# Two value chunks of the second unit moved beside its heads, key scaling moved to ScalarE, and a new table of expert rows per stage

## Chip, cores and metric

One core of a Trainium2 chip runs the whole program in one launch. Its engines are TensorE (PE: matmuls, with PEld its weight loads), VectorE (DVE), ScalarE (ACT), GpSimd (POOL, which issues the gathers) and SyncE (SP, which issues the plain loads); 16 DMA engines move the data. The metric is the device time of one execution in microseconds, as a median of several runs. A profiled execution gives the trace, with the clock granted to TensorE in each stretch (1.00 stands for its upper level of 2.4 GHz; its lower level is 1.2 GHz).

## What is computed

Two layers over 512 tokens of width 2048 in float32, each a token mixer beside a cross attention to 256 memory tokens, an output projection, a layer norm, a PEER expert layer and a second layer norm. Layer 0 mixes by gated DeltaNet, layer 1 by stick-breaking attention.

```python
for i in range(DEPTH):                      # DEPTH = 2
    if i % 2 == 0:
        q, k, v, z, b, a, qm = split(x @ gdn_w_in)
        mix = gated_deltanet(q, k, v, z, b, a, ...)   # q, k, v pass a causal convolution of width 4, then silu
    else:
        q, k, v, qm = split(x @ sb_w_in)
        mix = stick_breaking(q, k, v)
    mem_o = memory_attention(qm, mem, mem_w_kv[i])
    x = layer_norm(ALPHA * x + concat(mix, mem_o) @ w_out[i])
    x = layer_norm(ALPHA * x + peer(x, ...))

def peer(x, ...):                           # 16384 experts, 32 chosen per token
    expert, gate = two_stage_top_k(x @ w_q, sub_keys)
    h = einsum('td,ted->te', x, u_tab[expert])        # the "dots"
    return einsum('te,ted->td', gelu(h) * gate, v_tab[expert])   # the "values"
```

DeltaNet solves, per head and chunk of 64 tokens, a unit lower triangular system with right sides `v * beta` and `k * beta * exp(gcum)`; the last state update takes `k * exp(glast - gcum)`. The last two are two scaled copies of the keys, made from one transposed key block per head pair.

## The kernel before

**Units.** The work is cut into four units of 256 tokens: units 0 and 1 are the two halves of layer 0, units 2 and 3 those of layer 1. TensorE runs each unit through the same stages: projection (eight chunks of 256 output features, each 64 matmuls, L730), heads, memory attention, output projection, and queries with their scores ("back"). All engines synchronise by semaphores, and each runs its instructions in the order in which they are written.

**Fills.** Other projections (the gate z, the memory queries qm) are not run as a stage but in 32 pieces each, put between the beats of the heads (15 beats per pair of heads, four pairs; L803). TARGETS holds how many pieces are done by each beat: in unit 1 five fills (160 pieces) lie beside the 60 beats and the sixth beside the memory attention. In the trace a piece shows as two matmuls.

**Convolution.** In units 0 and 1 ScalarE evicts each projection chunk (L1220), VectorE convolves it (a history copy at L1600, one multiply L1608 and three multiply-adds L1610, each for two blocks), and ScalarE applies silu (L1269). Chunks 0 and 1 are queries, 2 and 3 keys, 4 to 7 values, two heads each. L1639 normalises queries and keys.

**Heads.** For a pair of heads (`delta_heads`) TensorE turns keys and values by matmul (banks "ktok" L851 and "vtok" L855); VectorE writes the two scaled copies of the keys, Kp (L1655) and Kd (L1659), four 128x128 pieces each, and ScalarE the values times beta (L1344). VectorE then makes kbT and qgT (L1665, L1667), which TensorE waits for (L883); ScalarE makes the decays (L1338, then the exponential L1350, for which VectorE waits at L1671). Five levels of inversion follow, each two rounds between TensorE (P at L906, TPU at L915 and L917) and VectorE (subtraction L1699, mask L1687).

**Experts.** The PEER layer of unit u-1 is worked off by VectorE during unit u: 64 slots, each a dot (L1964, one gathered row of U per token, 1 MB) and a value (L1988, one of V). POOL issues the gathers in this order (L678) into rings of three buffers. In this text a "row" is one dot or one value. Where rows stand in VectorE's stream is set by a planner when the program is built: ROWS_IN gives for each unit how many shares of the rows each stage gets; every planned matmul group has a weight, and before VectorE handles the group it works off the rows due. HELD_FROM is the step from which rows are held until the unit's first scores; the rest lie in and behind the routing (the top-k on VectorE, whose last result, idx L1949, lets the gathers of the next unit start). Unit 3's own experts form the tail: its values run on TensorE (L1160).

## Time and profile before

| | us |
|---|---|
| median of 3 runs | 2707.29 (2705.08 to 2708.77) |
| profiled execution, its own time | 2701.75 |
| span from its first to its last instruction | 2699.8 |
| TensorE busy | 2317.4 (86%) |
| VectorE busy | 1661.0 (62%) |
| ScalarE busy | 570.4 (21%) |
| unit 0, unit 1, unit 2, unit 3, tail (by the trace) | to 592, 596 to 1294, 1294 to 1814, 1814 to 2294, 2294 to 2700 |

The rows below come from these views. A window row holds start and end of a stretch, its length, the busy time of PE, PEld, DVE, ACT and POOL with the instruction counts, the granted TensorE clock, the busy share of the 16 DMA engines and GB/s. A timeline row holds start, duration, engine, line, operation and, in brackets, the idle time before it and what ended it. A row of the waits view says which engine, at which line, waited for what: total, times, longest. A row of the groups view holds the busy time and mean ns, then the idle time before the instructions and what ended it.

### The profile page before, as it was taken

To read this page: it belongs to the slowest core of one execution; us is meant where nothing else is said; L and a number is where in the kernel's file an instruction comes from. 1 tells how busy PE (TensorE), PEld (TensorE's weight loads), DVE (VectorE), ACT (ScalarE), POOL (GpSimd) and SP (SyncE) were. 2 spreads that over 40 slices of the span, in tenths; PEclk is the share of its full clock that TensorE was granted. 3 is DMA by queue.
4 is the path that set the end of the run, shared out by engine and by line. 5 is a ranking of instruction groups with operands and counts; after the bars stand their busy time and mean duration, and the time that the engine had idled before them with its cause. 6 is when DMAs were issued, how large, how long until landed. Compare 5 with 4: busy or idle time off the path is not lost. (4 is left out here: it accounts for less than half of the span.)

```text
span 2699.8 us, 28717 instructions
## 1 busy us (share of the span) xinstructions
PE 2317.4 (86%) x11556; PEld 1918.0 (71%) x11556; DVE 1661.0 (62%) x2386; ACT 570.4 (21%) x1060; POOL 752.7 (28%) x553
## 2 busy tenths in 40 slices
PE   7999999999878878899999748859999888077788
PEld 6888887898766767788788637858888678033233
DVE  1233331257788884678557777787677768875552
ACT  1332221122422222031104310320343111010101
POOL 1000000002433221422234433213354332554441
PEclk9999999999988878899999869979999899589998
DMA  4431124467877675988899989879999998899996
GB/s 175 151 119 63 63 86 173 178 230 285 357 297 281 254 263 215 423 324 334 336 403 390 408 339 406 327 281 369 381 394 393 370 408 316 354 369 422 383 422 226
DMA packets 95475, 807.75 MB, mean 299 GB/s; under 512 B 10544, under 2 KB 10608, under 8 KB 11760
## 3 DMA queue, kind: packets, MB, share of 16 engines
q0 software_dynamic: 73728, 536.90, 50.1%
q1 hardware_dynamic: 21616, 269.01, 25.3%
q8 instruction: 93, 1.52, 0.2%
q14 instruction: 38, 0.31, 0.0%
HBM read 797.48 MB, written 8.39 MB: 298 GB/s over the span
## 5 line engine op out<-in xcount | busy, mean ns | idle before, releaser
L1964 DVE CUSTOM_DVE_ANT_0 UR<-UR,X 128x2048 f32<-128x2048 f32 x256 | 588.2, 2298 | 197.5 <-DMA UR<-in_peer_u,idx 190.1
L678 POOL DMA_INDIRECT VR<-in_peer_v,idx x256 | 377.4, 1474 | 1084.0 <-DVE VR L1988 882.3
L678 POOL DMA_INDIRECT UR<-in_peer_u,idx x256 | 364.4, 1423 | 819.3 <-DVE idx L1949 588.8
L1988 DVE SCALAR_TENSOR_TENSOR VR<-VR,coef 128x2048 f32<-128x2048 f32 x186 | 436.9, 2349 | 99.0 <-DMA VR<-in_peer_v,idx 96.2
L1160 PE MATMUL acc<-VR,diag 128*128 128x512 f32 x512 | 246.6, 633 | 123.9 <-ACT diag L1519 69.0
L1160 PEld LDWEIGHTS acc<-VR,diag 128*128 128x128 f32 x512 | 99.7, 202 | 266.0 <-issue 166.1
L803 PE MATMUL acc<-XT,W 128*128 128x256 f32 x1024 | 266.5, 407 | 0.0
L738 PE MATMUL banks<-W,MIX 128*128 128x256 f32 x1032 | 235.3, 391 | 23.5 <-DMA W<-in_out_chunks 17.1
L730 PE MATMUL banks<-XT,W 128*128 128x256 f32 x1152 | 253.1, 381 | 0.0
L730 PEld LDWEIGHTS banks<-XT,W 128*128 128x128 f32 x1152 | 219.8, 191 | 32.9 <-issue 3.2
L738 PEld LDWEIGHTS banks<-W,MIX 128*128 128x128 f32 x1032 | 202.0, 197 | 56.2 <-issue 27.4
L803 PEld LDWEIGHTS acc<-XT,W 128*128 128x128 f32 x1024 | 199.5, 204 | 37.0 <-issue 9.7
L730 PE MATMUL acc<-XT,W 128*128 128x256 f32 x896 | 203.2, 390 | 8.5 <-ACT XT L1241 8.5
L730 PEld LDWEIGHTS acc<-XT,W 128*128 128x128 f32 x896 | 174.8, 196 | 36.0 <-issue 11.2
L1115 PE MATMUL banks<-XT,W 128*128 128x128 f32 x1344 | 157.0, 279 | 14.0 <-DMA W<-in_query_chunks 13.6
L1115 PEld LDWEIGHTS banks<-XT,W 128*128 128x128 f32 x1344 | 155.0, 196 | 15.8 <-issue 15.0
L738 PE MATMUL acc<-W,MIX 128*128 128x256 f32 x504 | 115.9, 392 | 11.0 <-DMA W<-in_out_chunks 6.3
L738 PEld LDWEIGHTS acc<-W,MIX 128*128 128x128 f32 x504 | 99.0, 197 | 27.2 <-issue 13.1
L801 PE MATMUL acc<-W,XT 128*128 128x256 f32 x512 | 114.1, 379 | 0.0
L801 PEld LDWEIGHTS acc<-W,XT 128*128 128x128 f32 x512 | 96.6, 190 | 12.7
L1220 ACT ACTIVATE MIX<-banks 128x256 f32<-128x256 f32 x95 | 36.3, 383 | 277.8 <-PE banks L906 127.9
L1115 PE MATMUL acc<-XT,W 128*128 128x128 f32 x704 | 83.8, 282 | 4.7 <-DMA W<-in_query_chunks 4.4
(347 smaller groups left out, 2726.9 us busy)
## 6 DMA issues: line engine op xcount, KB each, us to landing
W<-in_gdn_chunks SPq DMA_DIRECT2D x28, 2048.0 KB, 8.7
W<-in_sb_chunks SPq DMA_DIRECT2D x28, 2048.0 KB, 11.8
W<-in_out_chunks SPq DMA_DIRECT2D x32, 1536.0 KB, 10.1
W<-in_query_chunks SPq DMA_DIRECT2D x24, 2048.0 KB, 9.3
W<-in_kv_chunks SPq DMA_DIRECT2D x8, 2048.0 KB, 8.9
X<-in_x SPq DMA_DIRECT2D x3, 2048.0 KB, 9.8
R<-in_wide_norms SPq DMA_DIRECT2D x4, 1024.0 KB, 8.6
UR<-in_peer_u,idx POOLq DMA_INDIRECT x256, 10.5
```

The source lines that it names most:

```text
L678: pool.indirect_dma_start(ring[:, n % RING, :], None, rows, bass.IndirectOffsetOnAxis(idx[:, u % 2, t, s:s + 1], 0)).then_inc(landed[n % R ...
L730: last = pe.matmul(sub(ps, 2)[:, b, :], w[:, k, b * P:b * P + P], src[:, k, :], start=(k == 0), stop=(k == kt - 1))
L738: last = pe.matmul(sub(ps, 2)[:, i, :], src[:, k, t * P:t * P + P], w[:, k, :], start=(k == 0), stop=(k == kt - 1))
L801: last = pe.matmul(ps, a[:, k, cols], w[:, k, :], start=(k == 0), stop=(k == KT - 1))
L803: last = pe.matmul(ps, w[:, k, cols], a[:, k, :], start=(k == 0), stop=(k == KT - 1))
L1115: last = pe.matmul(ps[:, b, :], a[:, k, b * P:b * P + P], xT[:, k, t * P:t * P + P], start=(k == 0), stop=(k == KT - 1))
L1160: last = pe.matmul(acc[:, c, :], a, VR[:, n % RING, 512 * c:512 * c + 512], start=first, stop=(k % SLOTS == SLOTS - 1))
L1220: read(act.activation(dst, src, func, scale=scale), *name)
L1964: dve.tensor_tensor_reduce(a, a, X[:, TU * UNITS[u][1] + k // SLOTS, :], 1.0, 0.0, ALU.mult, ALU.add, hdot[:, gi, k % GROUP:k % GROUP + 1] ...
L1988: dve.scalar_tensor_tensor(out=a, in0=a, scalar=c, in1=VR[:, m % RING, :], op0=ALU.mult, op1=ALU.add).then_inc(v_freed[m % RING], 1)
```

## The change

Three edits go together. Chunks 6 and 7 of unit 1's projection (values of heads 4 to 7) become fills named "late" beside its heads: ScalarE evicts them into a buffer of their own (convlate), VectorE convolves them after the second level of pairs 1 and 2, and ScalarE applies silu after the fourth level. The fills beside unit 1's 60 beats go from 160 to 224 pieces. The scaling of the keys goes from VectorE to ScalarE in units 0 and 1. ROWS_IN and HELD_FROM get new numbers, and the first two projection chunks of units 1 and 3 now have a weight, so that rows lie beside them as well.

```diff
+    FIRST_OF = (NFIRST, NFIRST - 2, NFIRST, NFIRST)
-    ROWS_IN = ({}, {"proj": 20, "mix": 60, "memory": 5, "out": 22, "back": 5},
-               {"proj": 26, "mix": 50, "memory": 6, "out": 24, "back": 6},
-               {"proj": 22, "mix": 47, "memory": 6, "out": 23, "back": 5})
-    HELD_FROM = (0, 130, 130, 118)
+    ROWS_IN = ({}, {"proj": 19, "mix": 56, "memory": 5, "out": 25, "back": 7},
+               {"proj": 32, "mix": 47, "memory": 5, "out": 23, "back": 5},
+               {"proj": 27, "mix": 51, "memory": 6, "out": 23, "back": 5})
+    HELD_FROM = (0, 130, 130, 124)
...
-        FILLS.append(z[:2] + kv + z[2:3] + qm + z[3:] if l % 2 == 0 else v + qm)
+        late = [("late", u, w) for w in range(FIRST_OF[u], NFIRST)]
+        if late:
+            FILLS.append([z[0], late[0], z[1], late[1], z[2]] + qm + z[3:])
+        else:
+            FILLS.append(z[:2] + kv + z[2:3] + qm + z[3:] if l % 2 == 0 else v + qm)
...
-            load("proj", u, w)
-            plan("proj", u, w, cost=0.0 if w < 2 and u != 2 else 1.0)
+            if w < FIRST_OF[u]:
+                load("proj", u, w)
+                plan("proj", u, w)
...
+        convlate = R[:, 6144:6664].rearrange("p (b t) -> p b t", b=2)
...
                 for w in range(NFIRST):
-                    by_feature(group("proj", u, w), weights("proj", u, w), xT, KT)
+                    if w < FIRST_OF[u]:
+                        by_feature(group("proj", u, w), weights("proj", u, w), xT, KT)
...
+                    elif what == "late":
+                        dst = convlate[:, :, 3:3 + T]
...
+                experts_full(act, "ktok", u, j)
+                ps = sub(bank("ktok", u, j))
+                for i in range(SUB):
+                    h, t = 2 * j + i // 2, i % 2
+                    ins = act.activation(sub(Kp_of[f])[:, i, :], ps[:, t, :], ACT.Copy, scale=bexpg[:, t, h:h + 1])
+                ins.then_inc(kv_scaled, 1)
+                for i in range(SUB):
+                    h, t = 2 * j + i // 2, i % 2
+                    ins = act.activation(sub(Kd_of[f][j % 2])[:, i, :], ps[:, t, :], ACT.Copy, scale=eg[:, t, H + h:H + h + 1])
+                read(ins, "ktok", u, j)
...
+                    if n == 3 and FIRST_OF[u] <= 5 + j < NFIRST:
+                        late_silu(u, 5 + j)
...
+            def late_silu(u, w):
+
+                act.wait_ge(conv_made, 8 * UNITS[u][1] + w + 1)
+                v = vT[:, 2 * w - 8:2 * w - 6, :]
+                act.activation(v, v, ACT.Silu).then_inc(qkv_made, 1)
...
+            def late_conv(u, w):
+
+                fill_was_read(dve, "late", u, w)
+                link(dve.tensor_copy(convlate[:, :, 0:3], hist[:, 2 * w:2 * w + 2, :]))
+                convolve(w, convlate, vT[:, 2 * w - 8:2 * w - 6, :])
...
-                experts_full(dve, "ktok", u, j)
-                ps = sub(bank("ktok", u, j))
-                for i in range(SUB):
-                    h, t = 2 * j + i // 2, i % 2
-                    ins = dve.tensor_scalar(sub(Kp)[:, i, :], ps[:, t, :], bexpg[:, t, h:h + 1], None, ALU.mult)
-                ins.then_inc(kv_scaled, 1)
-                for i in range(SUB):
-                    h, t = 2 * j + i // 2, i % 2
-                    ins = dve.tensor_scalar(sub(Kd[j % 2])[:, i, :], ps[:, t, :], eg[:, t, H + h:H + h + 1], None, ALU.mult)
-                read(ins, "ktok", u, j)
+                experts.before("ktok", u, j)
...
                     level(n + 2)
+                    if n == 1 and FIRST_OF[u] <= 5 + j < NFIRST:
+                        late_conv(u, 5 + j)
```

Counted in VectorE's stream, the rows (dots and values) of each stage go so: unit 1 projection 20 to 19, heads 60 to 56, memory 5 to 5, output 22 to 25, back and first scores 6 to 8. Unit 2 up to the end of its projection 26 to 32, heads 50 to 47, memory 6 to 5, output 24 to 23, back 7 to 6. Unit 3 projection 22 to 26, heads 46 to 49, memory 6 to 6, output 23 to 22, back 5 to 5, routing of its first tile 10 to 4.

**Place one: VectorE at the end of unit 1's projection.** L1964 with the row below it is one dot (hdot its result), L1988 a value; X<-banks is the scaling of the keys, then kbT and qgT. Before:

```order
L1964 ISA UR,hdot<-UR,X 128x2048
L1964 ISA hdot 128x1
L1988 SCALAR_TENSOR_TENSOR VR<-VR,coef 128x2048
L1655 TENSOR_SCALAR X<-banks,bexpg 128x128 x4
L1659 TENSOR_SCALAR X<-banks,eg 128x128 x4
L1665 TENSOR_TENSOR X<-R,banks 128x512
L1667 TENSOR_TENSOR X<-R,banks 128x512
```

After, where a dot is L1999, a value L2023, a norm L1681, and kbT and qgT L1698 and L1700:

```order
L2023 SCALAR_TENSOR_TENSOR VR<-VR,coef 128x2048
L1999 ISA UR,hdot<-UR,X 128x2048
L1999 ISA hdot 128x1
L1681 SCALAR_TENSOR_TENSOR R<-R,MIX 128x512 x2
L1698 TENSOR_TENSOR X<-R,banks 128x512
L1700 TENSOR_TENSOR X<-R,banks 128x512
```

The last two norms now stand right ahead of kbT; no convolution, no row and no key scaling lies between them. The convolution that stood behind the last norm (chunk 7) is gone from here.

**Place two: VectorE in the second pair of heads of unit 1, behind its second level.** Before (subtraction L1699, mask L1687, then a dot, a value and a state update L1731):

```order
L1699 TENSOR_TENSOR R<-R,banks 128x512 x2
L1687 TENSOR_TENSOR X<-MIX,lvl 128x512
L1964 ISA UR,hdot<-UR,X 128x2048
L1964 ISA hdot 128x1
L1988 SCALAR_TENSOR_TENSOR VR<-VR,coef 128x2048
L1731 SCALAR_TENSOR_TENSOR R<-R,eg,banks 128x128 x2
```

After (subtraction L1732, mask L1720, state update L1766):

```order
L1732 TENSOR_TENSOR R<-R,acc 128x512
L1720 TENSOR_TENSOR X<-MIX,lvl 128x512
L1655 COPY R<-hist 128x2x3
L1644 TENSOR_SCALAR R<-R,small_sb 128x256 x2
L1646 SCALAR_TENSOR_TENSOR R<-R,small_sb 128x256 x6
L1999 ISA UR,hdot<-UR,X 128x2048
L1999 ISA hdot 128x1
L2023 SCALAR_TENSOR_TENSOR VR<-VR,coef 128x2048
L1766 SCALAR_TENSOR_TENSOR R<-R,eg,banks 128x128 x2
```

The late convolution (nine instructions) stands between the mask and the next dot, while the dot and the value keep their places.

**Place three: VectorE in the routing of unit 3's first tile, ahead of idx.** Before:

```order
L1922 MAX MIX<-MIX 128x8 x4
L1925 MAX_INDEX MIX<-MIX 128x8 x4
L1988 SCALAR_TENSOR_TENSOR VR<-VR,coef 128x2048
L1928 TENSOR_TENSOR MIX<-MIX 128x32
L1930 TENSOR_SCALAR MIX<-MIX 128x32
L1931 TENSOR_SCALAR MIX<-MIX 128x32
L1932 CAST MIX<-MIX 128x64
L1964 ISA UR,hdot<-UR,X 128x2048
L1964 ISA hdot 128x1
L1937 TENSOR_TENSOR R<-MIX,iota 128x512 x2
L1988 SCALAR_TENSOR_TENSOR VR<-VR,coef 128x2048
L1941 TENSOR_TENSOR R<-R,MIX 128x512 x2
```

After:

```order
L1957 MAX MIX<-MIX 128x8 x4
L1960 MAX_INDEX MIX<-MIX 128x8 x4
L1963 TENSOR_TENSOR MIX<-MIX 128x32
L1965 TENSOR_SCALAR MIX<-MIX 128x32
L1966 TENSOR_SCALAR MIX<-MIX 128x32
L1967 CAST MIX<-MIX 128x64
L1972 TENSOR_TENSOR R<-MIX,iota 128x512 x2
L1999 ISA UR,hdot<-UR,X 128x2048
L1999 ISA hdot 128x1
L1976 TENSOR_TENSOR R<-R,MIX 128x512 x2
```

Both values of this stretch have left the routing and the dot has stayed, one step later; over the whole routing up to idx ten rows became four.

## Rows read from the trace of the kernel before

**Rows 1.** Windows by stage: window, length, PE, PEld, DVE, ACT, POOL, PEclk, DMA, GB/s.

```profile
147.00:391.00 244.00, 243.65 (x1442) 214.01 (x1442) 87.45 (x175) 64.81 (x142) 0.00 (x0) 0.99 0.22 79
596.50:726.30 129.80, 129.79 (x603) 113.67 (x604) 99.10 (x207) 38.81 (x49) 38.96 (x26) 0.95 0.80 311
726.30:1005.90 279.60, 222.08 (x1184) 187.29 (x1183) 239.32 (x280) 70.02 (x145) 90.56 (x63) 0.85 0.73 275
...
1055.20:1156.00 100.80, 91.51 (x385) 78.06 (x386) 61.98 (x59) 3.27 (x5) 39.59 (x22) 0.91 0.90 372
...
1294.00:1416.70 122.70, 121.88 (x545) 104.46 (x545) 69.51 (x52) 6.18 (x11) 38.73 (x25) 0.98 0.91 368
1416.70:1555.60 138.90, 124.15 (x593) 109.03 (x593) 102.49 (x76) 54.05 (x71) 60.12 (x40) 0.94 0.95 392
...
1813.80:1935.50 121.70, 120.90 (x544) 103.75 (x545) 87.00 (x113) 6.37 (x12) 45.95 (x29) 0.99 0.92 371
1935.50:2095.00 159.50, 159.48 (x801) 142.20 (x802) 117.87 (x91) 70.36 (x86) 73.69 (x45) 1.00 0.95 383
...
2356.00:2699.80 343.80, 272.25 (x608) 119.08 (x608) 178.42 (x234) 38.56 (x86) 137.71 (x114) 0.92 0.90 364
```

**Rows 2.** Waits of PE in unit 1: engine, line, releaser, total, times, longest.

```profile
PE banks L906 <- DVE R L1699: 20.6, 10, 4.2
PE banks L890 <- DVE R L1682: 10.7, 3, 6.5
```

**Rows 3.** Waits of DVE from 596.5 to 746.

```profile
DVE hist L1602 <- ACT R L1220: 26.8, 8, 8.7
```

**Rows 4.** Behind unit 3: the first gather by its indices, and a dot of the tail.

```profile
2296.51 2.92 POOL L678 DMA_INDIRECT UR<-in_peer_u,idx  x1 [11.08 <-DVE idx L1949]
...
2512.50 2.29 DVE L1964 CUSTOM_DVE_ANT_0 UR<-UR,X 128x2048 f32<-128x2048 f32 x1 [2.68 <-DMA UR<-in_peer_u,idx]
```

**Rows 5.** PE timeline: the sixth projection chunk of unit 1, and the first L883.

```profile
682.91 13.98 PE L730 MATMUL banks<-XT,W 128*128 128x256 f32 x64
...
743.28 2.05 PE L883 MATMUL banks<-X,R 128*128 128x128 f32 x8 [7.67 <-DVE X L1665]
```

**Rows 6.** DVE timeline: the convolution of chunk 5, and kbT.

```profile
697.69 0.17 DVE L1602 COPY hist<-R 128x6 f32<-128x6 f32 x1 [0.56 <-ACT R L1220]
697.89 0.62 DVE L1608 TENSOR_SCALAR R<-R,small_sb 128x256 f32<-128x256 f32 x2
698.54 2.71 DVE L1610 SCALAR_TENSOR_TENSOR R<-R,small_sb 128x256 f32<-128x256 f32 x6
...
742.45 0.69 DVE L1665 TENSOR_TENSOR X<-R,banks 128x512 f32<-128x512 f32 x1
```

**Rows 7.** Groups of DVE in unit 1's heads, 726.3 to 1005.9, shapes apart.

```profile
L1964 DVE CUSTOM_DVE_ANT_0 UR<-UR,X 128x2048 f32<-128x2048 f32 x32 | 73.6, 2299 | 2.7 <-DMA UR<-in_peer_u,idx 1.7
L1988 DVE SCALAR_TENSOR_TENSOR VR<-VR,coef 128x2048 f32<-128x2048 f32 x31 | 72.9, 2350 | 0.9
...
L1655 DVE TENSOR_SCALAR X<-banks,bexpg 128x128 f32<-128x128 f32 x16 | 4.5, 343 | 0.2 <-PE banks L851 0.2
```

**Rows 8.** Windows of the fills alone (L803), heads of units 0 and 1.

```profile
147.00:391.00 244.00, 107.89 (x448) 82.86 (x448) 0.99 0.22 79
726.30:1005.90 279.60, 98.05 (x320) 67.20 (x320) 0.85 0.73 275
```

**Rows 9.** ACT from 596.5: groups, then its timeline in the second pair.

```profile
L1269 ACT ACT_TABLE_LOAD x5 | 6.4, 1283 | 0.1
...
L1344 ACT ACTIVATE X<-banks,bg 128x128 f32<-128x128 f32 x16 | 4.5, 358 | 0.0
...
801.16 0.60 ACT L1350 ACTIVATE MIX<-banks 128x512 f32<-128x512 f32 x1 [2.76 <-PE banks L870]
```

**Rows 10.** Waits in unit 2: DVE from 1294 to 1420, PE from 1294 to 1815.

```profile
DVE X L1841 <- PE banks L1102: 33.6, 4, 16.5
...
PE acc L1057 <- DVE XT L1767: 33.4, 1, 33.4
```

More of the change, by code:

```diff
@@ L1602, in project, with convolve @@
                     link(dve.tensor_copy(hist[:, 2 * w:2 * w + 2, :], convin[:, r, :, T:T + 3]))
[L1603 to L1614 removed]
+                    convolve(w, convin[:, r, :, :], convout[:, r, :, :])
+            def convolve(w, before, after):
+                for i in range(4):
+                    for b in range(2):
+                        c, o = convw[:, 2 * w + b, i:i + 1], after[:, b, :]
+                        src = before[:, b, i:i + T]
+                        if i == 0:
+                            ins = dve.tensor_scalar(o, src, c, None, ALU.mult)
+                        else:
+                            ins = dve.scalar_tensor_tensor(out=o, in0=src, scalar=c, in1=o, op0=ALU.mult, op1=ALU.add)
+                        if i == 3 and b == 1:
+                            link(ins, conv_made)
+                        elif b == 1:
+                            link(ins)
+            def late_conv(u, w):
+                fill_was_read(dve, "late", u, w)
+                link(dve.tensor_copy(convlate[:, :, 0:3], hist[:, 2 * w:2 * w + 2, :]))
+                convolve(w, convlate, vT[:, 2 * w - 8:2 * w - 6, :])
             def gates(u):
```

26 lines of the change are left out of this document (9 added, 17 removed).

## Prediction, on record before the changed kernel was run

> **What bounds the kernel now.** I read the windows by stage first [rows 1], because each stage has a limit of its own. In unit 0's heads TensorE is busy for 243.65 of 244.00 us at a granted clock of 0.99. In unit 1's heads it is busy for 222.08 of 279.60 us at 0.85, and VectorE for 239.32: neither is full, so the two wait for each other in turn. The waits view shows TensorE's side, mostly the subtraction that follows each round of the inversion, 20.6 us in ten waits, and 10.7 at the start of it [rows 2]. In unit 1's projection TensorE has no idle time (129.79 of 129.80 us), while VectorE waits 26.8 us for chunks that ScalarE has yet to evict [rows 3]. In units 2 and 3 the transfers are near their limit: the DMA share is 0.91 to 0.95, at 368 to 392 GB/s [rows 1]. In the tail each dot is 2.29 us of work behind 2.68 us of waiting for its row [rows 4], thus 4.97 us for a dot and a value, 2.48 us of transfer for one row. So unit 1 has room on the transfers (0.80 and 0.73) and no single engine that is full; units 2, 3 and the tail have little room on anything.
>
> **Unit 1, projection.** Two chunks leave the stage; one is 13.98 us [rows 5], so TensorE reaches the heads 28.0 us earlier. That is a gain only as far as VectorE follows: before, TensorE waited 7.67 us for kbT, which VectorE made at 742.45 to 743.14 [rows 5, 6]. The change takes away all that stood between: the convolution of chunk 7, two dots, two values and the key scaling. I follow VectorE from the eviction of chunk 5, which TensorE's unchanged order keeps at 697.69 [rows 6]. Behind it now stand the convolution (0.17 + 0.62 + 2.71 and gaps, 3.6 us), two values and two dots (2 x 2.35 + 2 x 2.30 = 9.3 us [rows 7]), two norms of kbT's shape (1.4) and kbT (0.7): 712.7 us at the earliest. Nineteen rows less four now stand ahead of chunk 5's convolution, ten before; the five more cost 5 x 2.33 = 11.6 us (2.33 is the mean row, 146.5/63), and VectorE's waits for earlier chunks, at most 26.8 us with the last two in it [rows 3], cover most of that. I take 714.5 us, that is **-28.6**. Bounds: -30.4 if all is covered, -20 if most of the 11.6 comes through.
>
> **Unit 1, the rest of the heads** (262.8 us from kbT to 1005.9). On TensorE 128 more fill matmuls. Their price is 98.05/320 = 0.306 us each in these heads as they are, 107.89/448 = 0.241 in unit 0's [rows 8], and 13.98/64 = 0.218 in the projection [rows 5]: 28.0 to 39.2 us. I take 30.8, unit 0's, since there the fills leave no gaps. On VectorE four rows less (-9.3), 24 scalings less (24 x 0.343 = -8.2 [rows 7]), and two late convolutions more, each 3.67 [rows 6] (+7.4): -10.1. The chunks' weights (two loads by SP, 2 MB each, the transfer of two rows) go from a stage with a DMA share of 0.80 to one with 0.73 and four rows less, and the gathers keep their order on POOL: nothing, or 4 x 2.48 = 9.9 us if they held up TensorE. Neither sum counts in full. TensorE is idle for 57.5 us of the stage, VectorE for 40.3 [rows 1], so I take VectorE (with what it waits for) as the later one in 57.5/97.8 = 0.59 of the time. Then fills add 0.41 x 30.8 = +12.6, and VectorE's relief is 0.59 x -10.1 = -6.0. Third, more work on TensorE means fewer gaps; unit 0's heads, without gaps, have a clock of 0.99 against 0.85. Half of that way is 0.92: the old 222 us become 205, and 0.41 of the 17 is -7.0. Sum **0**, bounds -16 (VectorE alone sets the stage, clock at 0.99) and +46.6 (fills at 0.306 on the chain in full, and the late convolutions too).
>
> The Trainium skill (*TensorE: Matmul & The Clock Gate*, Part 1) says that a gate halves the array's clock after idleness and lifts it with activity; the two windows agree with that, 0.85 with gaps against 0.99 without.
>
> On ScalarE the key scaling adds eight instructions for each pair. The nearest row is its own scaling of the values, 0.358 us for the same 128x128 [rows 9], so 2.9 us, against 2.7 on VectorE. Behind it in ScalarE's queue stands the exponential of the decays, which VectorE waits for; in the second pair ScalarE was idle for 2.76 us right ahead of it [rows 9]. That covers it but for 0.1 us: nothing. Without this cover it would be 3 x 2.9 = +8.7 us; the two late silu add a load of tables each way (1.283 us [rows 9]), 5.1 us in all, in idle time of an engine that is busy for a quarter of the stage. The late steps add two waits. VectorE waits for the evicted chunk, with the next dot, value and subtraction queued behind, and ScalarE for the convolution, with the next eviction of P behind that TensorE needs. By TARGETS the first late chunk ends at 64/3.73, the 18th beat, so in the third beat of the pair whose second level lets it in some six beats later, and silu stands two levels on: nothing, or a beat each (279.6/60 = 4.7 us) if ScalarE lags. In unit 0 TensorE alone is full, so the moved scaling is worth nothing there, and it would cost up to 4 x 2.9 us if TensorE waited for it.
>
> The Trainium skill (*Trainium Architecture — The Big Picture*, "The five engines, in one table") speaks against this edit: ScalarE is not for simple arithmetic, VectorE being up to about three times as fast per element. By that rule a piece would take 3 x 0.343 = 1.03 us on ScalarE, 8.2 us for a pair, 5.5 beyond the cover, in three pairs +16 and the sum 16 us worse. The row says 0.358 against 0.343, so here the rule has no weight.
>
> **Unit 1, output and back.** Three and two rows more. In the output stage the DMA share is 0.90, and VectorE has 38.8 us without work [rows 1], mostly waiting for rows, so more rows lengthen it by 3 x 2.33 = 7.0. The two in back stand beside TensorE's queries and ahead of the routing, and none of TensorE's longest waits in unit 1 lies there [rows 2]: nothing, or 4.7 without that cover. I take **+6**, bounds 0 and +12.
>
> **Unit 2.** Six rows more lie in its projection, where VectorE waited 33.6 us for TensorE's banks [rows 10]; three fewer in the heads and one fewer in memory, output and back each. At the memory attention TensorE waits 33.4 us for VectorE, which is behind with its rows [rows 10]. If VectorE's time decides, the six rows (14.0 us) fit its gaps and the six fewer later are -14. If the transfers decide, three rows more before the memory attention are 3 x 2.48 = +7.4, against 0.09 x 122.7 + 0.05 x 138.9 = 18 us of DMA time that is free there [rows 1]. I take **-6**, bounds -14 and +7.
>
> **Unit 3.** Six rows more up to the routing (14.9 us of transfer); free are 0.08 x 121.7 + 0.05 x 159.5 = 18 us [rows 1], and VectorE has 76 us of gaps there. I take **+2**, bounds 0 and +10. In the first routing, ten rows become four. POOL waited 11.08 us for the indices from there before its first gather for the tail [rows 4], and the tail is a chain of transfers, so what comes earlier here ends earlier: 6 x 2.33 = -14.0 in full, 0 if the transfers were behind anyway. I take **-12**, near the end for which the wait of POOL speaks. HELD_FROM does no more than say where these six go.
>
> **Sum**: -28.6 + 0 + 6 - 6 + 2 - 12 = -38.6. On the profiled execution's 2701.75 that is 2663; the median of the runs is 5.5 us above it, so **2669 us**.
>
> **Rivals.**
> *The fills are on the chain.* TensorE and VectorE alternate in the heads, and a piece put between beats delays the next subtraction wherever TensorE is the later one. For it: a fill matmul takes 0.306 us there, against 0.218 in the projection, and VectorE too is idle for 40.3 us. Against: 57.5 us of idle TensorE. By how much the heads (counted from kbT) grow decides: with 46.6 us the time is 2669 + 46.6 = 2716, **slower than before**; the point is growth by 38. With some 23 us, half of it, 2692.
> *VectorE alone sets the heads.* All fills fall into the 57.5 us, VectorE's -10.1 counts in full, and the clock at 0.99 takes 14% of VectorE's 40.3 us of waiting (-5.6): -16, 2653.
> *The rows only change place.* In units 2, 3 and the tail the transfers decide, and the number of rows is the same; a new table then moves waits and not the end. Unit 1 alone counts: -28.6 + 6 = -22.6, some 2685. For it: the DMA shares of 0.91 to 0.95. Against: 33.4 us in which TensorE waits for VectorE, and POOL's wait for the indices.
>
> **How the numbers follow.** Forecast 0.48. VectorE sets the heads 0.15 (2653). Rows only change place 0.10 (2685). Fills on the chain 0.27: 0.10 with growth of 15 to 33 us (about 2692), 0.07 with 33 to 44, which ends within 0.2% of before, and 0.10 above that (2716). A difference of 0.2%, 5.4 us, is about what a measurement of this kernel can tell from none. Faster: 0.48 + 0.15 + 0.10 + 0.10 = 0.83; same 0.07; slower 0.10. The range leaves out the slow case, half of "same" and the low end of the gains (the bounds' own sum, -30 - 16 - 14 - 14, would give 2633 by the median): 2638 to 2704.
>
> **What the changed profile would show.** TensorE's first kbT wait ends near 714 if the projection's step is right. From there to the memory attention some 263 us; much more, with the waits for the subtraction shrunk and VectorE's own waits for TensorE grown, is the first rival. The granted clock in the heads should be above 0.85, near 0.92. In unit 2 the wait of 33.4 us at the memory attention should be some 25. POOL's first gather for the tail should come some 14 us sooner after the first scores, and the tail keep 4.97 us for a dot and a value. The prediction falls if VectorE reaches kbT much later than 714, or if the heads grow by more than 38 us.

## The result and the profile after

The changed kernel takes 2693.49 us (median of 20 runs, 2670.94 to 2714.57) against 2708.39 before (2700.93 to 2718.54): a ratio of 0.9935, 95% interval 0.9918 to 0.9952. It is faster by 0.65%, some 17.6 us (the two medians alone differ by 14.9). The forecast was 38.6 us: the direction held and the time lies in the range, but the size was missed by more than half. The profiled execution has a span of 2693.1 us (before 2699.8).

Stage by stage, from the start of each stage on TensorE, for the profiled execution of before, three of the changed kernel and two of the best variant (below). Here the heads end with the first turn of the memory attention, 1012.7 us before, and not at 1005.9 as in [rows 1].

| us | before | changed | again | third | best | best again |
|---|---|---|---|---|---|---|
| unit 0 | 580.7 | 583.7 | 583.1 | 583.7 | 580.1 | 584.6 |
| unit 1 projection | 129.8 | 114.1 | 114.1 | 115.8 | 108.9 | 108.9 |
| unit 1 heads | 286.4 | 282.7 | 282.3 | 276.8 | 279.0 | 277.7 |
| unit 1 memory | 42.5 | 41.1 | 41.1 | 41.0 | 46.1 | 41.0 |
| unit 1 output | 100.8 | 106.4 | 108.5 | 108.2 | 108.2 | 104.2 |
| unit 1 back to unit 2 | 138.1 | 138.6 | 139.0 | 139.3 | 140.5 | 140.8 |
| unit 2 | 519.8 | 513.6 | 513.5 | 517.7 | 517.4 | 511.2 |
| unit 3 projection | 121.7 | 126.8 | 128.4 | 131.1 | 126.5 | 126.8 |
| unit 3 heads | 169.0 | 184.8 | 175.6 | 176.5 | 169.8 | 176.7 |
| unit 3 memory and output | 112.7 | 111.8 | 111.7 | 111.9 | 114.3 | 111.1 |
| unit 3 back to tail | 138.8 | 128.5 | 127.9 | 127.2 | 130.5 | 130.6 |
| tail | 343.8 | 345.0 | 343.8 | 346.0 | 345.6 | 343.9 |
| span | 2699.8 | 2693.1 | 2684.8 | 2691.0 | 2682.8 | 2673.8 |

The windows view of the changed kernel, with the columns of [rows 1], at unit 0's heads, unit 1's projection, the gap behind it, its heads and output, unit 2's projection, and unit 3's projection, heads and memory attention:

```profile
147.60:395.00 247.40, 245.40 (x1443) 215.21 (x1442) 78.85 (x143) 73.51 (x174) 0.00 (x0) 0.98 0.22 79
599.75:700.40 100.65, 100.65 (x474) 87.91 (x474) 89.78 (x188) 26.10 (x34) 34.59 (x24) 0.95 0.90 357
700.40:713.85 13.45, 0.00 (x0) 0.03 (x1) 13.11 (x15) 12.19 (x16) 6.02 (x4) 0.58 0.95 372
713.85:996.50 282.65, 244.32 (x1330) 207.10 (x1330) 221.18 (x253) 79.47 (x186) 65.97 (x58) 0.91 0.71 266
...
1037.60:1144.00 106.40, 89.89 (x384) 76.96 (x385) 69.00 (x65) 3.27 (x5) 39.83 (x24) 0.92 0.94 390
...
1282.65:1404.30 121.65, 120.90 (x544) 103.67 (x545) 78.47 (x57) 6.14 (x11) 39.13 (x28) 0.99 0.98 403
...
1796.24:1923.06 126.82, 121.90 (x544) 104.19 (x545) 96.78 (x119) 6.49 (x12) 43.13 (x32) 0.97 0.95 390
1923.06:2082.00 158.94, 158.94 (x797) 141.66 (x798) 118.71 (x94) 70.39 (x86) 78.78 (x46) 1.00 0.95 371
2082.00:2125.80 43.80, 14.24 (x53) 10.75 (x52) 30.17 (x37) 9.99 (x27) 15.42 (x12) 0.65 0.93 362
```

The second and third row are the heart of it. TensorE is through with the projection after 100.65 us instead of 129.79 [rows 1]; and then it stands still for 13.45 us, with VectorE busy for 13.11 of them and ScalarE for 12.19. In the heads (fourth row) TensorE is now busy for 244.32 us at a clock of 0.91, VectorE for 221.18: TensorE is now the busier of the two, but the stage is hardly shorter. TensorE's timeline there shows what it waits for and what the wait leaves behind:

```profile
700.02 0.38 PE L840 MATMUL banks<-ident,bg 128*16 128x128 f32 x2
713.85 0.66 PE L859 MATMUL acc<-ident,R 128*128 128x128 f32 x2 [13.46 <-DVE R L1681]
714.31 1.06 PE L863 MATMUL acc<-ident,R 128*128 128x128 f32 x4
715.16 2.77 PE L811 MATMUL acc<-XT,W 128*128 128x256 f32 x6
717.86 3.78 PE L871 MATMUL banks<-R,ident 16*128 16x256 f32 x8
721.56 3.78 PE L811 MATMUL acc<-XT,W 128*128 128x256 f32 x8
725.14 1.62 PE L878 MATMUL banks<-tri_le,MIX 128*128 128x128 f32 x8
726.60 1.89 PE L811 MATMUL acc<-XT,W 128*128 128x256 f32 x8
...
728.77 1.06 PE L891 MATMUL acc<-X,R 128*128 128x128 f32 x8
```

L859 is the first turn of the keys, and it waits for L1681, the last norm of queries and keys on VectorE. Behind the wait two groups of eight take 3.78 us each; the same eight fill matmuls (L811) take 1.89 us further on, half of that. ScalarE's timeline in the same gap:

```profile
699.18 1.28 ACT L1279 ACT_TABLE_LOAD   x1
...
701.12 1.28 ACT L1537 ACT_TABLE_LOAD   x1
...
702.64 1.28 ACT L1337 ACT_TABLE_LOAD   x1
...
704.64 1.28 ACT L1340 ACT_TABLE_LOAD   x1
...
706.58 1.28 ACT L1279 ACT_TABLE_LOAD   x1
...
708.53 1.28 ACT L1337 ACT_TABLE_LOAD   x1
...
710.53 1.28 ACT L1340 ACT_TABLE_LOAD   x1
711.82 0.63 ACT L1340 ACTIVATE MIX<-MIX 128x512 f32<-128x512 f32 x1
```

Silu, gelu, logarithm, exponential, silu, logarithm, exponential: seven loads of 1.28 us in a row, and the last exponential, which the last norm needs, ends at 712.45. On VectorE the four rows that stand ahead of the norms end at 712.34. Both chains arrive together. In unit 3 the waits of PE and DVE from 1796 to 2300 and to 2126 show the other loss:

```profile
PE banks L1065 <- DVE XT L1802: 25.6, 2, 23.5
```

```profile
DVE VR L2023 <- DMA VR<-in_peer_v,idx: 39.3, 19, 5.5
DVE UR L1999 <- DMA UR<-in_peer_u,idx: 29.8, 24, 6.9
```

TensorE waits 23.5 us at the memory attention (7.7 before) for VectorE, which has waited 69 us for gathered rows (34 before). In the other two executions of the changed kernel these are 14.3 and 15.2 us of TensorE and 63 and 64 us of VectorE.

### The profile page after: what moved, and what is told of

Read it like the earlier page. It is cut to its first block and busy times, and to the rows that moved or that the text cites. A ratio compares the mean times of both kernels' runs of the same rounds, so it can differ in the third digit from the quotient of the medians.

```text
span 2693.1 us, 28699 instructions
## 1 busy us (share of the span) xinstructions
PE 2297.2 (85%) x11556; PEld 1902.8 (71%) x11556; DVE 1646.0 (61%) x2320; ACT 584.3 (22%) x1122; POOL 731.2 (27%) x553
## 5 line engine op out<-in xcount | busy, mean ns | idle before, releaser
L1999 DVE CUSTOM_DVE_ANT_0 UR<-UR,X 128x2048 f32<-128x2048 f32 x256 | 588.6, 2299 | 219.8 <-DMA UR<-in_peer_u,idx 208.3
L685 POOL DMA_INDIRECT VR<-in_peer_v,idx x256 | 362.4, 1416 | 1105.8 <-DVE VR L2023 897.6
L685 POOL DMA_INDIRECT UR<-in_peer_u,idx x256 | 356.5, 1393 | 816.3 <-DVE idx L1984 608.5
L2023 DVE SCALAR_TENSOR_TENSOR VR<-VR,coef 128x2048 f32<-128x2048 f32 x186 | 437.1, 2350 | 127.7 <-DMA VR<-in_peer_v,idx 124.7
L737 PE MATMUL banks<-XT,W 128*128 128x256 f32 x1344 | 297.3, 383 | 8.1 <-ACT XT L1249 8.1
L737 PEld LDWEIGHTS banks<-XT,W 128*128 128x128 f32 x1344 | 256.9, 192 | 47.6 <-issue 12.6
L811 PE MATMUL acc<-XT,W 128*128 128x256 f32 x1152 | 288.8, 399 | 0.0
L811 PEld LDWEIGHTS acc<-XT,W 128*128 128x128 f32 x1152 | 220.1, 199 | 38.9 <-issue 8.8
L745 PEld LDWEIGHTS banks<-W,MIX 128*128 128x128 f32 x1032 | 202.2, 197 | 58.7 <-issue 29.7
L1123 PE MATMUL banks<-XT,W 128*128 128x128 f32 x1344 | 158.2, 281 | 11.0 <-DMA W<-in_query_chunks 10.7
L1123 PEld LDWEIGHTS banks<-XT,W 128*128 128x128 f32 x1344 | 156.2, 197 | 12.6 <-issue 12.1
L737 PE MATMUL acc<-XT,W 128*128 128x256 f32 x576 | 129.9, 388 | 4.1 <-DMA W<-in_sb_chunks 4.1
L737 PEld LDWEIGHTS acc<-XT,W 128*128 128x128 f32 x576 | 112.3, 195 | 21.4 <-issue 5.5
L745 PE MATMUL acc<-W,MIX 128*128 128x256 f32 x504 | 114.1, 388 | 10.0 <-DMA W<-in_out_chunks 8.7
L809 PE MATMUL acc<-W,XT 128*128 128x256 f32 x512 | 114.3, 379 | 0.0
L1228 ACT ACTIVATE MIX<-banks 128x256 f32<-128x256 f32 x105 | 40.1, 383 | 293.9 <-PE banks L914 151.1
## 6 DMA issues: line engine op xcount, KB each, us to landing
X<-in_x SPq DMA_DIRECT2D x3, 2048.0 KB, 14.6
UR<-in_peer_u,idx POOLq DMA_INDIRECT x256, 11.4
```

What stands on the lines that cost most here:

```text
L685: pool.indirect_dma_start(ring[:, n % RING, :], None, rows, bass.IndirectOffsetOnAxis(idx[:, u % 2, t, s:s + 1], 0)).then_inc(landed[n % R ...
L737: last = pe.matmul(sub(ps, 2)[:, b, :], w[:, k, b * P:b * P + P], src[:, k, :], start=(k == 0), stop=(k == kt - 1))
L745: last = pe.matmul(sub(ps, 2)[:, i, :], src[:, k, t * P:t * P + P], w[:, k, :], start=(k == 0), stop=(k == kt - 1))
L809: last = pe.matmul(ps, a[:, k, cols], w[:, k, :], start=(k == 0), stop=(k == KT - 1))
L811: last = pe.matmul(ps, w[:, k, cols], a[:, k, :], start=(k == 0), stop=(k == KT - 1))
L1123: last = pe.matmul(ps[:, b, :], a[:, k, b * P:b * P + P], xT[:, k, t * P:t * P + P], start=(k == 0), stop=(k == KT - 1))
```

## The experiments

### The three edits, alone and in pairs

*Key scaling alone* (e_act), put on the kernel before:

```diff
...
+                    ins = act.activation(sub(Kp_of[f])[:, i, :], ps[:, t, :], ACT.Copy, scale=bexpg[:, t, h:h + 1])
...
-                    ins = dve.tensor_scalar(sub(Kp)[:, i, :], ps[:, t, :], bexpg[:, t, h:h + 1], None, ALU.mult)
...
```

> The kernel before with one edit: the scaling of the keys goes from VectorE to ScalarE. Theory A (the moved scaling delays ScalarE's exponential, for which VectorE waits): unit 0's heads are 3 us longer, as in the changed kernel (247.9 to 251.2 us); in unit 1's heads VectorE's 9 us less are partly taken back; sum 0 to -4 us. Theory B (ScalarE has the room, as the prediction had it): unit 0 unchanged, unit 1's heads 4 to 9 us shorter, sum -4 to -9 us.

*Late chunks alone* (e_late), the changed kernel with VectorE's key scaling and the old table:

```diff
-    ROWS_IN = ({}, {"proj": 19, "mix": 56, "memory": 5, "out": 25, "back": 7},
+    ROWS_IN = ({}, {"proj": 20, "mix": 60, "memory": 5, "out": 22, "back": 5},
...
-                plan("proj", u, w)
+                plan("proj", u, w, cost=0.0 if w < 2 and u != 2 else 1.0)
```

> The kernel before with the two late chunks alone (key scaling on VectorE, row table as before). Theory A (the heads of unit 1 begin when the last two norms are done, and VectorE and ScalarE reach those only at the time that the changed kernel shows, so about half of the 28 us is lost in a wait at the first turn of the keys): TensorE waits 10 us or more at the heads' start, unit 1 is 5 to 15 us shorter, the total 2695 to 2705. Theory B (the table of rows is what lost the gain): unit 1 is 25 us shorter, the total some 2683.

*Table alone* (e_rows), put on the kernel before, with the new numbers of ROWS_IN and HELD_FROM and:

```diff
-            plan("proj", u, w, cost=0.0 if w < 2 and u != 2 else 1.0)
+            plan("proj", u, w)
```

> The kernel before with the new row table alone (ROWS_IN, HELD_FROM, a weight for the first two chunks), eight projection chunks as before. Theory A (the table gains in unit 2 and in the routing and gives it back in unit 3, whose memory attention then waits for VectorE, which waits for gathered rows): unit 2 -6, unit 3 up to its first scores +10 to +20, the routing -11, total within 10 us of before. Theory B (unit 3's loss comes from unit 1's earlier end and not from the table): unit 3 unchanged, total -15 us.

*The changed kernel again* (after_again):

> The changed kernel once more, for the spread of its stages. If unit 3's 23.5 us wait at the memory attention belongs to the kernel, it is above 15 us here too; if it was one execution's contention for the transfers, it is nearer to the 7.7 us of before, and the span is shorter by as much.

*Without the late chunks* (a_nolate, and once more as a_nolate2):

```diff
-    FIRST_OF = (NFIRST, NFIRST - 2, NFIRST, NFIRST)
+    FIRST_OF = (NFIRST, NFIRST, NFIRST, NFIRST)
```

> The changed kernel without the late chunks: eight projection chunks in unit 1 again, key scaling on ScalarE and the new row table kept. Theory C (the late chunks give back in the heads what they take from the projection; key scaling and table make the gain): unit 1's projection 14 us longer than in the changed kernel, its heads 14 us shorter, total within 6 us of the changed kernel. Theory D (the late chunks are the main gain, as the prediction had it): total 15 to 28 us above the changed kernel, some 2710.

> The kernel with key scaling and table but without the late chunks, once more, since its profiled execution was 17 us faster than its median. If its heads of 273 us belong to it, they are 271 to 276 again, and the late chunks cost the heads 9 us for 14 us of projection; if that execution was an exception, they are near 282.

*Without the moved key scaling* (a_vkey): the changed kernel with the first diff of this section undone.

> The changed kernel with the scaling of the keys on VectorE again; late chunks and new table kept. Theory C (VectorE's time in the heads counts almost in full): unit 1's heads 9 to 14 us longer than in the changed kernel, unit 0's heads 2 us shorter, total 2697 to 2704. Theory D (it counts for 0.59 of 9 us, as the prediction had it): heads 5 us longer, total 2692 to 2696.

*Without the table* (e_latekey): the changed kernel with the second diff of this section.

> The changed kernel with the whole row table, HELD_FROM and the weights of the first two chunks as before. Theory J (the late chunks need the new table, since without it twenty rows stand beside four chunks and VectorE is later at the norms): TensorE reaches the heads no earlier than 120 us after the start of unit 1's projection (114 in the changed kernel, 130 before), total 2697 to 2703. Theory K (the table's parts cancel): total as the changed kernel's, 2689 to 2695.

| late chunks | scaling on ScalarE | new table | ratio to before, interval |
|---|---|---|---|
| | yes | | 0.9978 [0.9959, 0.9997] |
| yes | | | 0.9978 [0.9959, 0.9998] |
| | | yes | 0.9974 [0.9959, 0.9990] |
| yes | yes | | 0.9978 [0.9964, 0.9991] |
| | yes | yes | 0.9990 [0.9977, 1.0004]; again 1.0002 [0.9981, 1.0024] |
| yes | | yes | 0.9936 [0.9912, 0.9961] |
| yes | yes | yes | 0.9935 [0.9918, 0.9952]; again 0.9933 [0.9914, 0.9952] |

The table answers D against C for a_nolate: without the late chunks next to nothing is left of the gain, though by the ratios its time lies only 15 to 18 us above the changed kernel's, at the low end of D's 15 to 28. Without the moved scaling all of the gain is there. The late chunks and the new table carry the change. The late chunks need the table: with the old one (e_latekey) TensorE reaches the first turn of the keys only 126.0 us after the start of the projection (124.6 in e_late, 114.1 in the changed kernel), because twenty rows stand beside four chunks; TensorE waits 17.2 us for the norms there, and before that 7.8 us for another result of VectorE (at L840). So J held in its place, and its total is 2704.88, just above the 2697 to 2703 expected. Whether the table alone is worth less than beside the late chunks isn't shown: without the moved scaling, the two alone make 0.0022 and 0.0026, together 0.0064, and the intervals reach 0.0025 to either side.

One plain caution about profiles: both profiled executions of a_nolate (2689.65 and 2688.26 us) were faster than all its other runs (medians 2704.81 and 2705.22), so a stage table of one execution does not have to add up to the difference of the medians. By the profiles the late chunks shorten unit 1 up to the memory attention by 5 to 11 us (401.4 and 403.6 us without them, 392.5 to 396.8 with); where the rest of the 15 to 18 us lies they don't show.

What became of the other expectations: In e_act unit 0 did as theory A said (251.2 us), while unit 1's heads were 11.4 us shorter, more than either theory allowed. e_late waited 17.0 us at the first turn and ended at 2702.58, as its theory A said, with unit 1 up to the memory attention 4.7 us shorter instead of 5 to 15. In e_rows unit 3 up to its first scores was 16.6 us longer and unit 2 7.1 us shorter, so A held there against B, but its routing gained 4.9 us and not 11. In a_vkey neither theory held: unit 1's heads were not longer at all. In after_again the wait was 14.3 us, between its two answers. a_nolate2 repeated the heads of 273 us (273.9).

The scaling on ScalarE shortens unit 1's heads where no late chunks are there (275.0 in e_act, 286.4 before) and not clearly where they are (276.8 to 282.7 against 280.5 in a_vkey). In unit 0 the heads are mostly 251.2 us with it (247.9 before, 247.8 in e_rows and a_vkey). They were 251.1 in e_late too, without it, and 249.4 to 249.5 in six executions, two of them (a_best_u3 and best_again, below) without it, so part of these 3 us is the clock (PEclk 0.97 against 1.00 in e_late's first 100 us) and not the edit. In the changed kernel's first 100 us TensorE is busy for 100.81 of 102.70 us, before for 102.47, so some 1.7 us are waits.

### The start of unit 1's heads

*Norms first on both engines* (a_norms), on the changed kernel:

```diff
-                    if 4 <= w < 8:
+                    if 4 <= w < 8 and (w < 6 or FIRST_OF[u] == NFIRST):
...
+                    if w == 5 and FIRST_OF[u] < NFIRST:
+                        inverse_pair(u)
...
+            def inverse_pair(u):
+                f = UNITS[u][1]
+                for i in (2, 3):
+                    full(act, "l2", u, i)
+                    act.wait_ge(qk_normed, 4 * f + i - 1)
+                    act.activation(rs[i % 2], bank("l2", u, i), ACT.Ln, bias=eps[:, 1:2]).then_inc(bank_read[BANK_OF[PLAN["l2", u, i]]], 1)
+                for i in (2, 3):
+                    was_read(act, "l2", u, i)
+                    act.activation(rs[i % 2], rs[i % 2], ACT.Exp, scale=-0.5).then_inc(inverse_norm, 1)
...
-                experts.before("l2", u, i)
+                if i < 2 or FIRST_OF[u] == NFIRST:
+                    experts.before("l2", u, i)
```

> The changed kernel with the last two inverse norms of unit 1 ahead of the two silu on ScalarE, their two table loads each merged into one pair, and VectorE's last two norms ahead of the four rows beside chunk 5. Theory E (the chain of loads on ScalarE and the rows on VectorE, which both end at 712.4, hold up the first turn of the keys): TensorE's wait of 13.5 us at the heads' start falls to 6 to 8 us and unit 1 is 5 to 7 us shorter, total some 2684 to 2688. Theory F (the wait only moves to kbT, since the four rows now stand between): unit 1 unchanged within 2 us.

*ScalarE's half alone* (a_actn): the same diff without its last three lines.

> Half of the variant with the norms pulled forward: only ScalarE's two inverse norms come first, VectorE's norms stay behind the four rows. If ScalarE's loads alone held the heads' start, TensorE's first wait falls from 13.5 to some 8 us as in the full variant; if VectorE's rows hold it as well (both ended at 712.4), the wait stays at 12 to 13.5.

With both halves the projection is 108.9 us instead of 114.1, with 8.3 us of wait: E, against F. With ScalarE's half alone it is 117.1 with 16.4 us of wait. Those 3 us more come from the order on ScalarE: the gelu now stands behind the norms' loads, and VectorE, whose next rows need it (coef), waits for it:

```profile
703.88 2.35 DVE L2035 SCALAR_TENSOR_TENSOR VR<-VR,coef 128x2048 f32<-128x2048 f32 x1
709.29 0.17 DVE L2022 TENSOR_TENSOR coef<-gel,gate 128x8 f32<-128x8 f32 x1 [3.06 <-ACT gel L1549]
```

Without that wait the four rows would end 112.6 us after the start of the projection, as in the changed kernel (112.7). So VectorE's rows hold the start by themselves. That ScalarE's chain would hold it too, with the rows moved alone, was not run; it is read from the trace, where its last exponential ends at 712.45. By the medians a_norms is 9 us below the changed kernel (2684.43 against 2693.49), by the ratios 2 us (0.9928 [0.9909, 0.9946]), and the intervals overlap. TensorE's timeline of the best variant (below), which has the same edit, after the shorter wait:

```profile
705.02 0.66 PE L859 MATMUL acc<-ident,R 128*128 128x128 f32 x2 [8.30 <-ACT R L1228]
...
708.99 1.99 PE L871 MATMUL banks<-R,ident 16*128 16x256 f32 x8
710.90 1.99 PE L811 MATMUL acc<-XT,W 128*128 128x256 f32 x8
...
715.80 1.06 PE L891 MATMUL acc<-X,R 128*128 128x128 f32 x8
```

What is left of the wait now ends with an eviction by ScalarE (L1228), which stands behind the two silu and the gelu. The same L871 takes 1.99 us instead of 3.78, and from L859 to L891 it is 10.8 us instead of 14.9. The 5.2 us less of waiting belong to the edit. The 4.1 us of clock need not: the third execution of the changed kernel had them behind the full wait.

```profile
715.32 0.66 PE L859 MATMUL acc<-ident,R 128*128 128x128 f32 x2 [13.45 <-DVE R L1681]
...
718.97 1.99 PE L871 MATMUL banks<-R,ident 16*128 16x256 f32 x8
...
725.78 1.06 PE L891 MATMUL acc<-X,R 128*128 128x128 f32 x8
```

Of the eleven executions with a wait of 13.45 to 17.2 us there, eight took 14.6 to 15.0 us from L859 to L891 and three (this one, a_actn and e_latekey) 10.3 to 10.7. All four with a wait of 8.3 us took 10.7 to 10.8.

### What the heads pay for

*Fills left out* (e_nofill):

```diff
+                    if name[0] == "late":
+                        if k == KT - 1:
+                            last = pe.matmul(ps, w[:, k, cols], a[:, k, :], start=True, stop=True)
...
```

> The changed kernel in which the late chunks' fills are left out but for the last of 16 steps of each half: 2 x 2 x 15 of their 2 x 32 pieces, 120 of 128 matmuls in the trace's count, so the values of heads 4 to 7 are not computed; waits, eviction, convolution and silu stay. Theory G (TensorE is now the later engine in the heads, and a fill matmul counts nearly in full, 0.22 to 0.31 us): unit 1's heads 22 to 35 us shorter than the changed kernel's 282. Theory H (the 0.41 of the prediction): 12 to 15 us shorter. Theory I (the fills lie in waits): under 5 us.

*Late convolutions cut to a first multiply* (e_noconv):

```diff
-                convolve(w, convlate, vT[:, 2 * w - 8:2 * w - 6, :])
+                for b in range(2):
+                    ins = dve.tensor_scalar(vT[:, 2 * w - 8 + b, :], convlate[:, b, 0:T], convw[:, 2 * w + b, 0:1], None, ALU.mult)
+                link(ins, conv_made)
```

> The changed kernel in which each late convolution does its first multiply only (copy and two instructions of nine; the values of heads 4 to 7 are not right): 2 x 2.7 us less on VectorE. Theory L (VectorE's instructions between the rounds count in full): unit 1's heads 4 to 6 us shorter than 279 to 283. Theory M: within 2 us.

*Twenty rows out of the heads* (e_rowsout):

```diff
-    ROWS_IN = ({}, {"proj": 19, "mix": 56, "memory": 5, "out": 25, "back": 7},
+    ROWS_IN = ({}, {"proj": 19, "mix": 36, "memory": 5, "out": 45, "back": 7},
```

> The changed kernel with 20 of the 56 rows of unit 1's heads put into its output stage (mix 36, out 45). Theory L (a row on VectorE in the heads delays the next subtraction and counts in full): the heads 35 to 47 us shorter than 282, the output stage longer by about as much or more. Theory M (the rows lie where VectorE waits; the rounds between the engines set the stage): the heads under 15 us shorter, the total 25 us or more above the changed kernel.

The windows of the heads, first of e_nofill, then of e_noconv, then of e_rowsout with its output stage:

```profile
714.50:993.80 279.30, 229.94 (x1210) 196.28 (x1211) 221.21 (x253) 79.54 (x186) 64.96 (x58) 0.86 0.71 270
```

```profile
714.90:988.70 273.80, 238.93 (x1331) 203.27 (x1331) 215.85 (x241) 79.53 (x186) 67.40 (x58) 0.93 0.72 274
```

```profile
712.60:973.90 261.30, 237.95 (x1331) 204.67 (x1332) 169.06 (x217) 78.01 (x184) 35.94 (x37) 0.92 0.54 204
...
1016.40:1191.90 175.50, 94.14 (x385) 79.68 (x385) 121.49 (x102) 3.69 (x7) 79.71 (x46) 0.75 0.95 380
```

The heads of the changed kernel differ by 6 us between its own three executions (276.8 to 282.7), mostly by the clock behind the first wait. Counted from L891 to the memory attention, nine executions with the same rows, fills and convolutions lie at 264.2 to 268.2 us, mean 267.1 (the changed kernel three times, a_u3rows, a_actn, a_norms and the variants of the next section). From there e_nofill takes 264.4 us, e_noconv 258.9 and e_rowsout 246.3.

Leaving out the 120 fill matmuls thus gave back at most 3.8 us: I. TensorE's busy time falls by 14.4 us only, as its clock falls back from 0.91 to 0.86. Leaving out 5.4 us of late convolution gave 5.3 to 9.3 us: L for the convolution, which stands between two rounds. The kernel is at 0.9905 [0.9874, 0.9937] by two runs, e_nofill at 0.9924 [0.9894, 0.9953]. Twenty rows less, 20 x 2.33 = 46.6 us of VectorE, make 17.9 to 21.9 us: a row counts for somewhat less than half, neither L nor M. Put into the output stage the same rows cost 69.1 us there, at a DMA share of 0.95; that kernel is 1% slower than before (1.0099 [1.0065, 1.0133]) and 41 us above the changed kernel by the medians, as M expected.

### Unit 3's rows, and the best variant

*Unit 3's old rows in the changed kernel* (a_u3rows):

```diff
-               {"proj": 27, "mix": 51, "memory": 6, "out": 23, "back": 5})
-    HELD_FROM = (0, 130, 130, 124)
+               {"proj": 22, "mix": 47, "memory": 6, "out": 23, "back": 5})
+    HELD_FROM = (0, 130, 130, 118)
...
-                plan("proj", u, w)
+                plan("proj", u, w, cost=0.0 if w < 2 and u == 3 else 1.0)
```

> The changed kernel with unit 3's part of the row table as before (its numbers, HELD_FROM 118, no weight for its first two chunks). Theory C (six rows more ahead of unit 3's routing cost about what six fewer in it give): unit 3's projection and heads 12 to 20 us shorter than in the changed kernel, the stretch from back to tail 11 us longer, total between -8 and +2 us. Theory D (the early rows were free and the routing's 12 us are the gain): total +12 us.

*Norms first, and unit 0's scaling on VectorE* (a_best; once more, beside the changed kernel, as best_again and after_third): a_norms and

```diff
-                experts_full(act, "ktok", u, j)
+                if u:
+                    experts_full(act, "ktok", u, j)
...
+                if u == 0:
+                    experts_full(dve, "ktok", u, j)
...
```

> The changed kernel with the norms pulled forward on both engines, and the key scaling on VectorE in unit 0 and on ScalarE in unit 1 alone. Unit 0's heads 247.8 instead of 251.2 us, unit 1 as in the variant with the norms; total 3 us below that variant's 2684, some 2681. If unit 0's 3.3 us have another cause, its heads stay at 251.

*The same with unit 3's old rows* (a_best_u3): a_best with the first diff of this section.

> The variant with the norms pulled forward and unit 0's key scaling on VectorE, and unit 3's part of the row table as before the change. By the stages of the runs so far the old part makes unit 3's projection and heads 15 us shorter and the stretch from back to tail 10 us longer: total 3 to 8 us below that variant's 2677, some 2671. If the stages of single executions mislead, as in the changed kernel with the old part, the total is the same within 3 us or above.

> The changed kernel a third time, beside the best variant on the same chip. Its unit 3 heads (184.8 and 175.6 us in the first two executions) should again lie anywhere between 169 and 185 if the new rows there hang on the transfers; unit 1's projection 114 us, its heads 279 to 283.

> The variant with the norms pulled forward and unit 0's key scaling on VectorE, once more, since its first result rests on four runs. If it is really better, its total is 5 to 15 us below the changed kernel's in this call; if the four runs were lucky, within 3 us of it.

| kernel | ratio to before, interval |
|---|---|
| a_u3rows | 0.9945 [0.9929, 0.9961] |
| a_best_u3 | 0.9923 [0.9898, 0.9948] |
| a_best | 0.9862 [0.9839, 0.9885] |
| best_again, beside after_third | 0.9895 [0.9867, 0.9923] |
| after_third | 0.9943 [0.9920, 0.9965] |

Unit 3 from its projection to the tail took 541.4 to 548.2 us in the six executions with the old rows (mean 544.3) and 541.1 to 555.5 in the fourteen with the new (mean 547.3). The new rows shorten the stretch from back to tail by about 10 us and lose that and some more in projection and heads, by an amount that changes from one execution to the next: heads of 168.4 to 171.0 us with the old rows, 169.8 to 184.8 with the new. So the stages bear out theory C of a_u3rows against D (projection and heads 16 to 23 us shorter than in the changed kernel's three executions, back to tail 12 us longer). The times don't confirm a loss: undoing the new rows gained nothing in the changed kernel, and in the best variant the old rows are the slower ones. So what unit 3's part of the table is worth to the time stays open; the net gain of 10 us that was forecast here is not seen in the changed kernel. The expectation for a_best_u3, 2671 us, failed at 2685.25. Of the third execution's expectations unit 3's heads held (176.5 us); unit 1's projection (115.8) was 2 us above, its heads (276.8) 2 us below.

The best variant beats both kernels: 2676.64 us in its first four runs and 2680.36 in six more, beside which the changed kernel took 2693.04; there the two intervals just touch. Why it gains more than the 3 us expected over a_norms (2684.43) was not settled.

## Why the prediction missed

- **Unit 1's projection, -28.6: the step that failed.** VectorE was nearly where the prediction put it: its last norm ended at 713.76, 114.0 us after the projection's start, 3 us sooner than in the prediction's sum. Then kbT had to wait another 6.28 us for TensorE's broadcasts (L871) and ended at 720.72, 121.0 us after that start, against 146.6 before, 25.7 less. But the wait that the step followed was the wrong one. The order rows showed two norms right ahead of kbT, and the prediction priced them as 1.4 us of VectorE; it didn't see that TensorE's first turn of the keys needs them, and that its turns, the broadcasts and kbT come only behind that. Before, that turn had no wait, but only just: the last norm ended at 725.64, and TensorE came at 726.29. Now TensorE waits 13.46 us there, then works at half its speed for a while, and reaches L891 (before L883, [rows 5]) 129.0 us after the projection's start instead of 146.8: -17.8. In the other executions it is -17.9, and -20.6 where the clock came back sooner. ScalarE's seven loads in that gap weren't followed at all, though the prediction named its queue elsewhere.
- **The rest of the heads, 0.** From L891 to the memory attention 267.8 us, 267.5 and 266.3, before 269.4: -1.6 to -3.1. Without the late chunks it is 260.9 and 261.4 (a_nolate, a_nolate2), so rows and scaling took some 8 us off and the late chunks put 5 to 7 back; the prediction's terms for the two were -10.3 and +10.0. Inside the second the price was misplaced. Fills and their clock were charged with 12.6 - 7.0 = +5.6 and cost at most 3.8; the late convolutions were charged at 0.59 and count in full or more, the rows at 0.59 and count for 0.38 to 0.47. The guess on the clock, 0.92, met 0.91 to 0.94. So the sum hit in part by luck, and one share of idle time did not price what stands at different places between two engines that wait for each other. Of the rivals, the fills on the chain (+46.6) fell with e_nofill, and VectorE alone setting the heads fell too, as e_rowsout got back less than half of what it took away.
- **Key scaling, nothing on ScalarE.** In unit 0, where the prediction put nothing, the changed kernel's heads were 3.2 to 3.3 us longer, partly by the clock. In unit 1 it gains nothing clear where the late chunks are in. A piece took 0.36 us on ScalarE for Kp and 0.39 for Kd (L1357, L1361), against 0.34 on VectorE. The Trainium skill (*Trainium Architecture — The Big Picture*, "The five engines, in one table") has VectorE up to about three times as fast in simple arithmetic; these pieces don't show that factor.
- **Output and back, +6.** Output +5.6, +7.7 and +7.4 us, back 0.5 to 1.2: held, with the mechanism (rows at a DMA share of 0.94).
- **Unit 2, -6.** -6.2, -6.3 and -2.1. The size held, and it belongs to the table: four executions with the old rows took 518.0 to 520.2 us, the sixteen with the new 507.6 to 518.0. The place didn't hold: TensorE's wait at the memory attention went from 33.4 [rows 10] to 31.4, 33.7 and 35.2 and not to 25. The stages' own gains are small and spread over heads, output and back.
- **Unit 3 up to its first scores, +2: the second miss.** +20.0 in the first execution, +12.3 and +16.1 in the others. The prediction set 15 us of transfer against 18 us of free DMA time. But VectorE's waits for rows nearly doubled while the DMA share went from 0.92 to 0.95 in the projection and stayed at 0.95 in the heads, and in the projection TensorE itself now waits for its weights (L737: 4.1, 5.0 and 8.8 us; none in any of the six executions with the old rows). That the free time didn't lie where rows and weights were wanted is how these numbers read; no run varied it. The loss goes with the table's numbers for this unit: e_rows has it without the late chunks, a_u3rows doesn't. It is the third rival, the rows only changing place, in this one unit.
- **Routing, -12.** -10.3, -10.9 and -11.6; POOL's first gather by the new indices came 29.7 us after the first scores instead of 43.5, 13.8 sooner, as forecast, and a dot and a value of the tail still take 4.97 us:

```profile
2286.13 2.93 POOL L685 DMA_INDIRECT UR<-in_peer_u,idx  x1 [27.83 <-DVE idx L1984]
```

The two missed terms, 8 to 11 us in unit 1 and 10 to 18 in unit 3, with 3 in unit 0, make up most of the gap of 24 to 32 us between forecast and profile in the three executions; against the ratio's 17.6 us the gap is 21.

## What to carry to other kernels

When work leaves a stage, follow every engine to the first instruction of the next stage, and ask of each of its inputs when it is ready: the wait to price is the one that will be last, not the one that was. Where two engines take turns, a filler on the one that waits can be nearly free while time put between two rounds on the other can count in full, as the fills and the late convolutions did here, so take the price from a run that leaves the piece out, not from shares of idle time. And where transfers are at 0.95, check how much of the free time lies where the rows are wanted before moving rows ahead of a deadline.

## What was not expected of the hardware

After 13.46 us without a matmul TensorE ran at the lower of its two levels for some 11 us (3.78 us for L871). That is not fixed by the wait: of eleven executions with 13.45 to 17.2 us without a matmul at this place, eight stayed at the lower level that long and three for some 4 us only (1.99 us for L871), as did all four with a wait of 8.3. Two executions of one kernel differ by over 4 us in this way. And leaving out 120 matmuls took only 14.4 us off TensorE's busy time, as the clock granted in the heads went from 0.91 to 0.86: at 0.241 us [rows 8] they would have been 28.9. The remaining matmuls took longer with the gaps, so by this estimate filling the gaps paid for about half of the fills.
